# A mixture-of-experts kernel on one core: other rooms for three weights, the embedding gate in pieces of 256 columns, and the base added by VectorE

## The chip, the core and the metric

The kernel runs on one core of a Trainium2 chip. All data is float32. The metric is the device time in microseconds (us) of one execution, as the median of several; less is better. Inside the core TensorE multiplies matrices out of the on-chip memory (SBUF) into eight accumulation banks (PSUM, 128 rows of 512 float32 each), VectorE and ScalarE do the elementwise work, GpSimd (POOL) issues small loads, and SyncE (SP) issues the large loads, in the order of its program; the core's 16 DMA engines carry them.

## The reference, cut to what matters

Two blocks over 256 tokens of 1024 channels. The first mixes the tokens by four branches and normalises; then every token goes to the 4 best of 32 experts, and a gated embedding is added:

```python
x = _layernorm(DEEPNORM_ALPHA * x + mix, ln1_g, ln1_b, dt)
logits = x @ router_w + router_b          # top 4 of 32, softmax over them -> gate
# for each expert, on the tokens that picked it:
gu = xb @ w_gu[e] + b_gu[e]                # 1024 -> 2048
gate, up = min(gu[:, :1024], 7), clip(gu[:, 1024:], -7, 7)
y = ((up + 1) * gate * sigmoid(1.702 * gate)) @ w_down[e] + b_down[e]   # 1024 -> 1024
moe_out = sum of gate * y over a token's experts
ple = sigmoid(x @ ple_gate_w) * (p @ ple_proj_w)
x = _layernorm(DEEPNORM_ALPHA * x + moe_out + ple, ln2_g, ln2_b, dt)
```

The second block (attention over three scales, pooling, an output product) then runs on `x`; the change doesn't touch it.

## The kernel before, in words

The program has three stretches. The first block's mixing runs up to about 492 us of the profiled execution, the expert steps from there to about 1411 us, the second block after that.

**An expert step.** One step `i` takes 64 token slots (`CAP`) of one expert. On TensorE (`expert_step`, `pe`) it is: `gate_and_up(i)` with the product of the gathered tokens and `w_gu` in four quarters of 2 MB (L1482), and its bias (L1489); `scatter` (L1458), which adds the previous step's result, spread over the tokens, into the four banks `acc_bank`; `gather` of the next step's tokens (L1424); transposes (L1497, L1504, L1431); `down` with `w_down` in two halves of four rows (L1521). There are 32 steps here, one for each expert. The program writes steps 0 to 3 out, runs 4 to 7 in a loop, 8 to 23 in two loops that hold a piece of the embedding gate each step, 24 and 25, then 26 to 29 in a loop, and the last two written out. One `pe.matmul` of float32 shows as two MATMUL records in the profile.

**The weights.** An expert has 8 MB of `w_gu` and 4 MB of `w_down`, 12 MB together. `w_gu` has one room for each quarter: SP waits until TensorE has used a quarter (`gu_used`), and issues the next expert's (`expert_rows`, L629). The first half of `w_down` has two rooms, `expert_room(2)` for even steps and `more` for odd ones (`down_first`, L672). The second half has rows 0 to 2 in `expert_room(3)` or, for odd steps, in `extra`; row 3 lies in `expert_room(3)` for both, so its load (the second DMA of `down_second`, L677) waits until the step before has finished with the room (`y_full`). SP is one queue: a wait in it holds back every load behind it. For steps 4 and on (`expert_block`) the order is four quarters, first half, rows 0 to 2, wait, row 3. For steps 2 and 3 the halves of `w_down` come ahead of the quarters: `down_first(3)` waits for step 1's use of `more` (`down_used`), and the quarters of step 3 for step 2's.

**The embedding gate.** `PLEW` holds the 4 MB of `ple_gate_w` in the space of tensors that are dead by then. In each of steps 8 to 23, `embed(i, j)` (L1470) multiplies 8 x 128 rows by 128 columns into `x_bank`, ScalarE takes the sigmoid into `SGP` (L2029), and VectorE multiplies the piece of `base` (`p @ ple_proj_w`) by it (L2711). After step 23 VectorE adds `ALPHA * x1` to `base`. Ahead of step 26 `expert_bias` adds, for each of the four banks, `base` by a product with the identity (L1437) and the experts' biases weighted by the gates (`GTT` by `BD`, L1438).

**Ahead of the steps.** SP works through a list of units with a ring of three 2 MB slots; the last is `pp` (`ple_proj_w`, 1 MB), in the slot of `Wb A`. Then come expert 0's and 1's first weights and `PLEW` in two halves (L662, L664); expert 0's `expert_room(3)` waits for the use of `pp` (L666).

Of the kernel before, what the change touches and what calls it, by code (L numbers as in the profile page):

```python
# [220 lines left out]
def build(nc, ins, consts, outs):  # L221
    stack = ExitStack()
    with stack:
# [158 lines left out]
        GTT = room(at, T)[2 * EXPERTS:3 * EXPERTS]; at += T  # L382
# [4 lines left out]
        SGP = room(at, P); at += P  # L387
# [174 lines left out]
        def weights(name):  # L562
            return room(ring(unit_no(name)), *unit_source(name)[1])
# [34 lines left out]

        extra = CO[:, CONST["level64"][0]:CONST["level64"][0] + 3 * D].rearrange("p (k n) -> p k n", n=D)
# [25 lines left out]
        def _(sp):  # L625
# [5 lines left out]
            for n, name in enumerate(UNITS):  # L631
                if n >= 3:
                    sp.wait_ge(*unit_used(UNITS[n - 3]))
                src, _ = unit_source(name)
# [20 lines left out]
            ple_rows = ins["ple_gate_w"][0].rearrange("(k p) n -> p k n", p=P)  # L655
            sp.wait_ge(sig("merged"), 4)
            sp.dma_start(more[:, 1:4, :], expert_unit(1, 2)[0][:, 1:4, :]).then_inc(sig("odd_in_2"), 16)
            sp.wait_ge(*unit_used("out 0"))
# [15 lines left out]
            def down_second(e, odd, rows_, last=False):  # L674

                dst = extra if odd and rows_.start == 0 else expert_room(3)[:, rows_, :]
                sp.dma_start(dst, expert_unit(e, 3)[0][:, rows_, :]).then_inc(sig("last_row_in" if last else "odd_in_3" if odd else "expert_in_3"), 16)  # L677

            def expert_block(i, odd):
# [21 lines left out]
            down_second(1, True, slice(3, 4))  # L701
            down_second(2, False, slice(0, 3))
# [4 lines left out]
            def next_down_ahead(i, odd):  # L707

                sp.wait_ge(sig("down_used"), i)
                down_first(i + 1, not odd)  # L710
                sp.wait_ge(sig("y_full"), i)
                down_second(i % EXPERTS, odd, slice(3, 4))
                down_second(i + 1, not odd, slice(0, 3))

            next_down_ahead(2, False)
# [4 lines left out]
            sp.wait_ge(sig("y_full"), 3)  # L720
            down_second(3, True, slice(3, 4))
# [8 lines left out]
            for odd in range(2):  # L730
# [3 lines left out]
                down_second(EXPERTS - 2 + odd, odd, slice(0, 3))  # L734
                sp.wait_ge(sig("y_full"), before_two + (odd + 1))
                down_second(EXPERTS - 2 + odd, odd, slice(3, 4), last=odd == 1)
            sp.wait_ge(sig("ple_full"), 16)
# [87 lines left out]
        def _(pe):  # L825
            def unit(name):
                n = unit_no(name)
                pe.wait_ge(sig(f"unit_in_{n % 3}"), 16 * (n // 3 + 1))
                return weights(name)
# [622 lines left out]
            def scatter(tiles_=range(TT), first=False, counted=False):  # L1452


                for j in tiles_:
                    for half in range(2):
                        lo = CAP * half
                        mm = pe.matmul(acc_bank[2 * j + half][:, :], PTW[lo:lo + CAP, j * P:j * P + P], YSB[lo:lo + CAP, :],  # L1458
                                       start=first, stop=False, skip_group_check=True)
# [7 lines left out]
            def embed(i, j):  # L1467
# [39 lines left out]
            def down(i, odd, bank, h, last=False):  # L1507

                for u in range(2):
                    if odd:  # L1510
                        pe.wait_ge(sig(f"odd_in_{2 + u}"), (16 * i if last else 16 * i + 16) if u else 8 * i + 24)
                    else:
                        pe.wait_ge(sig(f"expert_in_{2 + u}"), 16 * i + 32 if u else 8 * i + 16)
                    for m in range(4):
                        w = expert_room(2 + u)[:, m, :]
                        if odd and 4 * u + m < 7:
                            w = extra[:, m, :] if u else more[:, m, :]
# [9 lines left out]
            def expert_step(i, tile, odd, before=None, down_now=True, embedded=False):  # L1527
# [1439 lines left out]
```

## Time and profile before

| | |
|---|---|
| median of 3 runs | 1730.97 us (1730.95 to 1731.19) |
| profiled execution, first to last instruction | span 1728.9 us; its own time with what lies around the span isn't on the page |
| TensorE busy | 1701.2 us, 98% |
| VectorE, ScalarE, GpSimd busy | 582.5, 265.1, 26.3 us |
| DMA | 540.52 MB, mean 313 GB/s |
| granted TensorE clock, mean | 0.999 of full speed |

How to read it: the page divides the span into 40 slices of 43.2 us and gives each engine's busy share of a slice in tenths; the DMA row does so for the 16 DMA engines, and the GB/s row says what they moved. The expert steps are slices 12 to 33. A row of the chain of waits is a piece of the chain that ended last, with the start, the length and what it was: a DMA in it means that the engine was held by that transfer, and its length runs from the issue.

### The profile page before, as it was taken

To read this page: it belongs to the slowest core of one execution; us is meant where nothing else is said; L and a number is where in the kernel's file an instruction comes from. 1 tells how busy PE (TensorE), PEld (TensorE's weight loads), DVE (VectorE), ACT (ScalarE), POOL (GpSimd) and SP (SyncE) were. 2 spreads that over 40 slices of the span, in tenths; PEclk is the share of its full clock that TensorE was granted. 3 is DMA by queue.
4 is the path that set the end of the run, shared out by engine and by line. 5 is a ranking of instruction groups with operands and counts; after the bars stand their busy time and mean duration, and the time that the engine had idled before them with its cause. 6 is when DMAs were issued, how large, how long until landed. Compare 5 with 4: busy or idle time off the path is not lost.

```text
span 1728.9 us, 24503 instructions
## 1 busy us (share of the span) xinstructions
PE 1701.2 (98%) x10237; PEld 1000.7 (58%) x10237; DVE 582.5 (34%) x1085; ACT 265.1 (15%) x455; POOL 26.3 (2%) x37
## 2 busy tenths in 40 slices
PE   9999999999999999999999999999999999999998
PEld 8787888888643433333333343433333338998885
DVE  4685368454331111111111111112121135544643
ACT  1323115002011111101010010101010122112211
POOL 1000000100000000000000000000000000000000
PEclk9999999999999999999999999999999999999999
DMA  9564332545799999999999999999999997443231
GB/s 343 196 257 159 146 123 100 174 164 195 265 405 426 418 425 426 428 427 428 428 428 428 426 428 427 429 426 428 427 429 426 430 394 272 188 154 147 98 141 48
DMA packets 64241, 540.52 MB, mean 313 GB/s; under 512 B 5416, under 2 KB 12360, under 8 KB 34724
## 3 DMA queue, kind: packets, MB, share of 16 engines
q1 hardware_dynamic: 58432, 528.42, 74.4%
q10 hardware_dynamic: 3956, 5.86, 1.2%
q0 software_dynamic: 1776, 5.10, 1.0%
q8 instruction: 63, 1.03, 0.2%
q14 instruction: 14, 0.11, 0.0%
HBM read 533.57 MB, written 5.78 MB: 312 GB/s over the span
## 4 chain that ended last, share of the span: by engine, by line
PE 92%; DMA 5%; DVE 2%; ACT 1%; issue 1%; SPq 0%; DVEq 0%; ACTq 0%
PE small L1482 24%; PE small L1521 12%; PE proj L854 10%; PE proj L1675 7%; PE proj L1038 5%; PE proj L1754 4%; PE proj L1458 3%; PE small L1424 3%; DMA arena<-in_expert_w_gu 3%; PE small L1470 2%; PE small L1117 2%; PE small L1489 2%; PE small L874 2%; PE proj L863 2%; PE small L1621 2%; PE small L1814 2%
## 5 line engine op out<-in xcount | busy, mean ns | idle before, releaser
L1482 PE MATMUL small<-arena 128*64 128x512 f32 x2048 | 446.7, 593 | 3.2 <-DMA arena<-in_expert_w_gu 1.9
L1482 PEld LDWEIGHTS small<-arena 128*64 128x64 f32 x2048 | 151.2, 137 | 282.8 <-issue 275.0
L1521 PE MATMUL small<-arena 128*64 128x512 f32 x1024 | 227.0, 595 | 8.3 <-ACT arena L2010 7.6
L2698 DVE TENSOR_SCALAR arena<-small 128x512 f32<-128x512 f32 x32 | 22.1, 692 | 535.0 <-PE small L1489 535.0
L854 PE MATMUL proj<-arena 128*128 128x256 f32 x832 | 182.9, 380 | 0.0
L854 PEld LDWEIGHTS proj<-arena 128*128 128x128 f32 x832 | 157.2, 190 | 21.8 <-issue 0.5
L1521 PEld LDWEIGHTS small<-arena 128*64 128x64 f32 x1024 | 74.3, 137 | 139.5 <-issue 138.5
L1675 PE MATMUL proj<-arena 128*128 128x128 f32 x1120 | 125.7, 275 | 0.5 <-ACT arena L2087 0.5
L1675 PEld LDWEIGHTS proj<-arena 128*128 128x128 f32 x1120 | 125.3, 192 | 0.7 <-ACT arena L2087 0.7
L2005 ACT ACTIVATE arena<-arena 128x512 f32<-128x512 f32 x32 | 20.2, 631 | 491.6 <-DVE arena L2698 491.6
L1835 ACT ACTIVATE arena<-proj 128x512 f32<-128x512 f32 (+2 forms) x72 | 41.6, 593 | 330.4 <-PE proj L854 130.1
L1038 PE MATMUL proj<-arena 128*128 128x256 f32 x384 | 87.2, 382 | 0.0
L1038 PEld LDWEIGHTS proj<-arena 128*128 128x128 f32 x384 | 71.4, 190 | 9.8
L1754 PE MATMUL proj<-arena 128*128 128x256 f32 x320 | 71.5, 381 | 0.5 <-DVE arena L2845 0.5
L1754 PEld LDWEIGHTS proj<-arena 128*128 128x128 f32 x320 | 59.9, 190 | 9.2 <-issue 1.0
L1458 PE MATMUL proj<-arena 64*128 64x512 f32 x256 | 63.6, 615 | 0.8 <-ACT arena L2045 0.8
L1424 PE MATMUL small<-arena 128*64 128x512 f32 x256 | 62.0, 605 | 0.0
L2711 DVE TENSOR_TENSOR arena<-arena 128x128 f32 x16 | 4.7, 292 | 168.2 <-ACT arena L2029 168.2
L2015 ACT ACTIVATE arena<-small 128x512 f32<-128x512 f32 x31 | 18.5, 598 | 208.9 <-PE small L1521 208.9
L2798 DVE TENSOR_TENSOR arena<-arena 128x1024 f32<-128x1024 f32 x40 | 49.0, 1225 | 3.8 <-DVE arena L2805 2.7
L1458 PEld LDWEIGHTS proj<-arena 64*128 64x128 f32 x256 | 22.1, 186 | 41.2 <-issue 41.0
L1424 PEld LDWEIGHTS small<-arena 128*64 128x64 f32 x256 | 15.5, 136 | 42.0 <-issue 41.8
(454 smaller groups left out, 1539.8 us busy)
## 6 DMA issues: line engine op xcount, KB each, us to landing
arena<-in_expert_w_gu SPq DMA_DIRECT2D x128, 2048.0 KB, 20.3
arena<-in_expert_w_down SPq DMA_DIRECT2D x31, 2048.0 KB, 27.9
arena<-in_expert_w_down SPq DMA_DIRECT2D x33, 1536.0 KB, 30.2
arena<-in_w_in_first SPq DMA_DIRECT2D x20, 2048.0 KB, 8.6
arena<-in_w_in SPq DMA_DIRECT2D x15, 2048.0 KB, 7.4
arena<-in_expert_w_down SPq DMA_DIRECT2D x33, 512.0 KB, 19.7
arena<-in_w_ada SPq DMA_DIRECT2D x6, 2048.0 KB, 12.0
arena<-in_w_branch SPq DMA_DIRECT2D x4, 2048.0 KB, 8.2
```

The costliest lines, as they stand in the source:

```text
L854: mm = pe.matmul(ps[:, m * T:m * T + T], lhs, XT[:, k, :], start=k == 0, stop=k == KD - 1)
L863: mm = pe.matmul(ps[:, :], XT[:, k, j * P:j * P + P], w[:, k, :], start=k == 0, stop=k == KD - 1)
L874: mm = pe.matmul(ps[:, m * T:m * T + T], w[:, k, (2 * i + m) * P:(2 * i + m + 1) * P], YT[b][:, k, :], start=k == 0, stop=k == KW - 1)
L1038: mm = pe.matmul(ps[:, m * T:m * T + T], w[:, k, quarter * P:quarter * P + P], XT[:, k, :], start=k == 0, stop=k == KD - 1)
L1424: mm = pe.matmul(bank[CAP * half:CAP * half + CAP, :], PICK[:, j, :], x1[:, j, half * W:half * W + W], start=j == 0, stop=j == 1, skip_gro ...
L1458: mm = pe.matmul(acc_bank[2 * j + half][:, :], PTW[lo:lo + CAP, j * P:j * P + P], YSB[lo:lo + CAP, :], start=first, stop=False, skip_group ...
L1482: mm = pe.matmul(bank[CAP * half:CAP * half + CAP, :], XG[:, k % 4, k // 4, :], w[:, k % 4, n * D + half * W:n * D + half * W + W], start= ...
L1521: mm = pe.matmul(bank[CAP * half:CAP * half + CAP, :], h[:, m, u, :], w[:, half * W:half * W + W], start=u == 0 and m == 0, stop=u == 1 an ...
L1675: mm = pe.matmul(split_bank(u, bank)[:, cols], lhs, rhs, start=first and m == 0 and k == 0, stop=k == 3, skip_group_check=True)
L1754: mm = pe.matmul(ps[:, m * T:m * T + T], w[:, k, (2 * b + m) * P:(2 * b + m + 1) * P], HT[:, k, :], start=k == 0, stop=k == KD - 1)
L1835: act.activation(dst, v, func).then_inc(sig("proj_out"), 1)
L2798: do(TTn(w[dst], w[a], w[b], op), "split_weights")
```

## The change

- `pp` gets a room outside the ring (`FREE`) and a signal of its own, and is loaded without a wait; its place in the ring stays empty. So expert 0's second half of `w_down` is loaded as soon as `Wb A` has been used.
- `last_row`, 4 KB wide per partition at `FREE + 2 * D`, holds row 3 of the second half for odd steps. The wait for `y_full` between rows 0 to 2 and row 3 goes; an even step's second half is one DMA of 2 MB. Expert 1's row 3 is loaded ahead of the steps.
- `PLEW` is loaded in four parts, two of them as soon as the branches are merged.
- `embed` takes 256 columns, in the odd steps 9 to 23: eight pieces. `SGP` is twice as wide.
- `expert_bias` keeps only the product of `GTT` and `BD`, and stands in step 1 behind `gate_and_up(1)`, with `start=True`; the scatter behind it adds.
- VectorE adds `base` into the four banks after step 25's copy of `PTW`, and TensorE waits for that ahead of step 26.

```diff
-        SGP = room(at, P); at += P
+        GTT, SGP = room(at, T)[2 * EXPERTS:3 * EXPERTS], room(at, T); at += T
+            return room(FREE if name == "pp" else ring(unit_no(name)), *unit_source(name)[1])
+        last_row = room(FREE + 2 * D, D)
...
+                src, _ = unit_source(name)
+                if name == "pp":
+                    sp.dma_start(weights(name), src).then_inc(sig("pp_in"), 16)
+                    continue
                 if n >= 3:
                     sp.wait_ge(*unit_used(UNITS[n - 3]))
...
+                    sp.dma_start(last_row, expert_unit(1, 3)[0][:, 3, :]).then_inc(sig("odd_in_3"), 16)
...
+            sp.wait_ge(*unit_used("Wb A"))
+            sp.dma_start(expert_room(3), expert_unit(0, 3)[0]).then_inc(sig("expert_in_3"), 16)
             sp.wait_ge(sig("merged"), 4)
             sp.dma_start(more[:, 1:4, :], expert_unit(1, 2)[0][:, 1:4, :]).then_inc(sig("odd_in_2"), 16)
+            ple_part(2)
+            ple_part(6)
...
             expert_rows(0, 1, 0)
-            sp.dma_start(PLEW[:, 0:4, :], ple_rows[:, 0:4, :]).then_inc(sig("ple_in"), 16)
+            ple_part(0)
             sp.wait_ge(sig("x1_done"), 2)
-            sp.dma_start(PLEW[:, 4:8, :], ple_rows[:, 4:8, :]).then_inc(sig("ple_in"), 16)
-            sp.wait_ge(*unit_used("pp"))
-            sp.dma_start(expert_room(3)[:, 0:3, :], expert_unit(0, 3)[0][:, 0:3, :]).then_inc(sig("expert_in_3"), 16)
-            sp.dma_start(expert_room(3)[:, 3:4, :], expert_unit(0, 3)[0][:, 3:4, :]).then_inc(sig("expert_in_3"), 16)
+            ple_part(4)
...
+            def down_second(e, odd, last=False):
+                src = expert_unit(e, 3)[0]
+                if not odd:
+                    sp.dma_start(expert_room(3), src).then_inc(sig("expert_in_3"), 16)
+                    return
+                sp.dma_start(extra, src[:, 0:3, :]).then_inc(sig("odd_in_3"), 16)
+                sp.dma_start(last_row, src[:, 3, :]).then_inc(sig("last_row_in" if last else "odd_in_3"), 16)
...
                 sp.wait_ge(sig("down_used"), i - 1)
                 down_first(e, odd)
                 sp.wait_ge(sig("y_full"), i - 1)
-                down_second(e, odd, slice(0, 3))
-                sp.wait_ge(sig("y_full"), i)
-                down_second(e, odd, slice(3, 4))
+                down_second(e, odd)
...
-                    pe.matmul(acc_bank[2 * j + half][:, :], ident, base[:, j, half * W:half * W + W], start=False, stop=False, skip_group_check=True)
-                    pe.matmul(acc_bank[2 * j + half][:, :], GTT[:, j * P:j * P + P], BD[:, half * W:half * W + W], start=False, stop=False, skip_group_check=True)
+                    pe.matmul(acc_bank[2 * j + half][:, :], GTT[:, j * P:j * P + P], BD[:, half * W:half * W + W], start=True, stop=False, skip_group_check=True)
...
-                    mm = pe.matmul(x_bank[:, 0:P], XT[:, k, j * P:j * P + P], PLEW[:, k, bass.ds((i % 8) * P, P)], start=k == 0, stop=k == KD - 1)
+                    mm = pe.matmul(x_bank[:, 0:T], XT[:, k, j * P:j * P + P], PLEW[:, k, bass.ds((2 * n % 8) * P, T)], start=k == 0, stop=k == KD - 1)
...
                     if before == 1:
                         pe.wait_ge(sig("proj_out"), proj_no("pp 3") + 1)
+                        for j in range(TT):
+                            expert_bias(j)
...
-            pe.wait_ge(sig("ple_mul"), 18)
-            for j in range(TT):
-                expert_bias(j)
+            pe.wait_ge(sig("ple_mul"), 10)
...
+            with dve.Fori(24, 26) as i:
+                expert_step(i)
+            dve.wait_ge(sig("ptw_full"), 27)
+            for j in range(TT):
+                for half in range(2):
+                    bank = acc_bank[2 * j + half]
+                    do(TTn(bank[:, :], bank[:, :], base[:, j, half * W:half * W + W], ALU.add))
+            dve.nop().then_inc(sig("ple_mul"), 1)
+            with dve.Fori(26, before_two + 1) as i:
+                expert_step(i)
```

## Rows read from the trace of the kernel before

**Rows 1.** The page: busy tenths and GB/s of the DMA engines in 40 slices.

```profile
DMA  9564332545799999999999999999999997443231
GB/s 343 196 257 159 146 123 100 174 164 195 265 405 426 418 425 426 428 427 428 428 428 428 426 428 427 429 426 428 427 429 426 430 394 272 188 154 147 98 141 48
```

**Rows 2.** Busy time by stretches: stretch, us, engines' busy us (instructions), clock, DMA share, GB/s.

```profile
655.22:682.57 27.35, 27.07 (x133) 9.71 (x130) 4.38 (x11) 4.30 (x6) 0.00 (x0) 1.00 1.01 427
...
857.17:886.65 29.48, 29.19 (x148) 11.32 (x146) 4.67 (x12) 3.29 (x6) 0.00 (x0) 1.00 1.01 427
...
495.90:1400.00 904.10, 892.16 (x4351) 336.06 (x4346) 144.58 (x360) 106.94 (x178) 0.00 (x0) 1.00 1.01 426
```

**Rows 3.** Waits of TensorE, 485 to 1415 us: who, for whom, us, times, longest.

```profile
PE small L1482 <- DMA arena<-in_expert_w_gu: 1.9, 2, 1.2
```

**Rows 4.** The chain of waits, expert steps: start us, length us, what.

```profile
1195.74 24.38 DMA arena<-in_expert_w_gu
...
1341.86 25.29 DMA arena<-in_expert_w_gu
...
1372.27 24.32 DMA arena<-in_expert_w_down
```

**Rows 5.** The page's groups: products of 128 rows by 256 columns.

```profile
L1038 PE MATMUL proj<-arena 128*128 128x256 f32 x384 | 87.2, 382 | 0.0
```

**Rows 6.** The chain again: eight products of 256 and of 128 columns, and one of L1438.

```profile
332.43 3.46 PE proj L1038 x16
...
737.27 1.98 PE small L1470 x16
...
1238.49 1.05 PE proj L1438 x2
```

**Rows 7.** VectorE in order of time: an addition that reads a bank.

```profile
441.62 0.69 DVE L2170 TENSOR_TENSOR arena<-small,arena 128x512 f32<-128x512 f32 x1 [2.39 <-PE small L874]
```

**Rows 8.** TensorE in order of time: the first use of GpSimd's router loads.

```profile
472.81 0.60 PE L1394 MATMUL proj<-arena 128*128 128x128 f32 x4
```

**Rows 9.** The page's DMA issues: the last of those loads, KB, us to landing.

```profile
arena<-in_p POOLq DMA_DIRECT2D x1, 256.0 KB, 8.9
```

**Rows 10.** SP's issues in order of time: start us, length us, line, what, count.

```profile
542.68 0.33 SPq L672 DMA_DIRECT2D arena<-in_expert_w_down  x1
546.11 1.88 SPq L677 DMA_DIRECT2D arena<-in_expert_w_down  x2
549.54 10.63 SPq L629 DMA_DIRECT2D arena<-in_expert_w_gu  x4
573.32 0.33 SPq L677 DMA_DIRECT2D arena<-in_expert_w_down  x1
576.97 10.55 SPq L629 DMA_DIRECT2D arena<-in_expert_w_gu  x4
```

**Rows 11.** L629, the four quarters of expert 1: issue length, first and last start, landing.

```profile
L629 SPq DMA_DIRECT2D arena<-in_expert_w_gu x4: 327/328/328, 496.0 to 506.3; - x4
...
DMA to landing us min/median/max: 7.2/9.4/11.6
```

**Rows 12.** L629, the quarters of expert 4.

```profile
L629 SPq DMA_DIRECT2D arena<-in_expert_w_gu x4: 333/338/351, 577.0 to 587.2; - x4
...
DMA to landing us min/median/max: 8.8/11.1/13.3
```

**Rows 13.** L629, the quarters of expert 5.

```profile
L629 SPq DMA_DIRECT2D arena<-in_expert_w_gu x4: 332/333/333, 604.1 to 614.4; - x4
...
DMA to landing us min/median/max: 11.5/13.7/15.9
```

**Rows 14.** L629, the quarters of expert 30.

```profile
L629 SPq DMA_DIRECT2D arena<-in_expert_w_gu x4: 327/333/339, 1331.6 to 1341.9; - x4
...
DMA to landing us min/median/max: 20.9/23.1/25.3
```

**Rows 15.** Busy time by stretches: TensorE's longest wait for a load.

```profile
1365.00:1368.00 3.00, 1.76 (x10) 0.41 (x8) 0.00 (x0) 0.00 (x0) 0.00 (x0) 1.00 1.01 431
```

More of the change, by code:

```diff
@@ L700, in _ @@
             sp.wait_ge(sig("y_full"), 1)
-            down_second(1, True, slice(3, 4))
-            down_second(2, False, slice(0, 3))
+            down_second(2, False)
             for u in range(2):
@@ L706, in _ @@
                     expert_rows(2, u, half)
[L707 to L715, printed above, removed]
+            sp.wait_ge(sig("down_used"), 2)
+            down_first(3, True)
+            sp.wait_ge(sig("y_full"), 2)
+            down_second(3, True)
             for u in range(2):
@@ L733, in _ @@
                 sp.wait_ge(sig("y_full"), before_two + odd)
[L734 to L737, printed above, removed]
+                down_second(EXPERTS - 2 + odd, odd, last=odd == 1)
+            sp.wait_ge(sig("ple_full"), 8)
             sp.dma_start(ln2g, ins["ln2_g"][0].partition_broadcast(P)).then_inc(sig("ln2_loaded"), 16)
@@ L827, in unit @@
                 n = unit_no(name)
+                if name == "pp":
+                    pe.wait_ge(sig("pp_in"), 16)
+                    return weights(name)
                 pe.wait_ge(sig(f"unit_in_{n % 3}"), 16 * (n // 3 + 1))
@@ L1450, in _, with scatter @@
             idle_filled()
-            def scatter(tiles_=range(TT), first=False, counted=False):
+            def scatter(tiles_=range(TT), counted=False):
                 for j in tiles_:
@@ L1458, in scatter @@
                         mm = pe.matmul(acc_bank[2 * j + half][:, :], PTW[lo:lo + CAP, j * P:j * P + P], YSB[lo:lo + CAP, :],
-                                       start=first, stop=False, skip_group_check=True)
+                                       start=False, stop=False, skip_group_check=True)
                         if counted:
@@ L1512, in down @@
                     else:
-                        pe.wait_ge(sig(f"expert_in_{2 + u}"), 16 * i + 32 if u else 8 * i + 16)
+                        pe.wait_ge(sig(f"expert_in_{2 + u}"), 8 * i + 16)
                     for m in range(4):
                         w = expert_room(2 + u)[:, m, :]
-                        if odd and 4 * u + m < 7:
-                            w = extra[:, m, :] if u else more[:, m, :]
+                        if odd:
+                            w = more[:, m, :] if u == 0 else extra[:, m, :] if m < 3 else last_row
                         if last and 4 * u + m == 7:
@@ L1525, in down, with expert_step @@
                 mm.then_inc(sig("y_full"), 1)
-            def expert_step(i, tile, odd, before=None, down_now=True, embedded=False):
+            def expert_step(i, odd, before=None, down_now=True, embedded=None, piece=None):
                 gate_and_up(i)
@@ L2015, in y_copied, with expert_step @@
                 act.activation(YSB, bank[:, :], ACT.Copy).then_inc(sig("y_ready"), 1)
-            def expert_step(i, embed, down_now=True):
+            def expert_step(i, piece=None, down_now=True):
                 sigmoid_of_gate(i)
@@ L2025, in expert_step @@
                     y_copied(i, y_bank)
-                if embed:
-                    act.wait_ge(sig("ple_full"), i - 7)
-                    act.wait_ge(sig("ple_mul"), i - 7)
-                    act.activation(SGP, x_bank[:, 0:P], ACT.Sigmoid).then_inc(sig("ple_sig"), 1)
+                if piece is not None:
+                    act.wait_ge(sig("ple_full"), piece - 3)
+                    act.wait_ge(sig("ple_mul"), piece - 3)
+                    act.activation(SGP, x_bank[:, 0:T], ACT.Sigmoid).then_inc(sig("ple_sig"), 1)
             with act.Fori(0, 8) as i:
-                expert_step(i, False)
-            with act.Fori(8, 24) as i:
-                expert_step(i, True)
+                expert_step(i)
+            with act.Fori(4, 12) as n:
+                expert_step(2 * n)
+                expert_step(2 * n + 1, n)
             act.wait_ge(sig("total_ready"), 1)
@@ L2678, in _, with expert_step @@
             LINKS = 3
-            def expert_step(i, tile, e=None, last=False):
+            def expert_step(i, e=None, last=False, piece=None):
                 link = [0]
@@ L2707, in expert_step @@
                 assert link[0] == LINKS
[L2708 to L2710 removed]
+                if piece is not None:
+                    n, tile = piece
+                    dve.wait_ge(sig("ple_sig"), n - 2)
+                    v = base[:, tile, bass.ds((2 * n % 8) * P, T)]
                     TTn(v, v, SGP, ALU.mult).then_inc(sig("ple_mul"), 1)
             with dve.Fori(0, 8) as i:
[L2714 removed]
+                expert_step(i)
             for j in range(TT):
[L2716 to L2724 removed]
+                with dve.Fori(4 * j + 4, 4 * j + 8) as n:
+                    expert_step(2 * n)
+                    expert_step(2 * n + 1, piece=(n, j))
+            dve.wait_ge(sig("ple_mul"), 9)
+            do(STT(base, x1, ALPHA, base, ALU.mult, ALU.add))
+            before_two = dve.value_load(total[0:1, 0:1], min_val=EXPERTS - 3, max_val=EXPERTS * T // CAP - 3)
+            with dve.Fori(24, 26) as i:
+                expert_step(i)
+            dve.wait_ge(sig("ptw_full"), 27)
[5 more added lines that the diff above has]
+            with dve.Fori(26, before_two + 1) as i:
+                expert_step(i)
+            expert_step(before_two + 1, EXPERTS - 2)
+            expert_step(before_two + 2, EXPERTS - 1, last=True)
             dve.wait_ge(sig("y_full"), before_two + 3)
```

67 lines of the change are left out of this document (24 added, 43 removed).

## The prediction

> **What bounds the kernel now.** I read the page's slices first: from slice 13 to 32, inside the expert steps, the DMA engines stand at 9 tenths and 418 to 430 GB/s, which no slice before or behind reaches [rows 1]. TensorE is at 98% on the same page, so the question is which of the two sets the end of the expert steps. The stretches say how close they are: a plain step takes TensorE 27.35 us, one with a piece of the embedding gate 29.48 us, and from 495.9 to 1400 us the loads run at 426 GB/s without a break worth the name [rows 2]. Expert 1's four quarters land at 496.0 + 7.2 = 503.2 to 506.3 + 11.6 = 517.9 us [rows 11], so 2 MB take 14.7 / 3 = 4.9 us and an expert's six units 29.4 us. That is 2.05 us more than a plain step and as much as one with a piece. The lag shows it: the fourth quarter lands 13.3 us after its issue for expert 4, 15.9 us for expert 5 and 25.3 us for expert 30 [rows 12 to 14]. A quarter's room is used again 27.35 - 3.4 = 23.9 us later (3.4 us is the spacing of the four issues, 10.3 / 3 [rows 11]). So TensorE is caught twice, for 1.9 us in all [rows 3], and the chain goes through just those loads, 24.38, 25.29 and 24.32 us long, the last of them the last unit but two [rows 4]. The load stream sets the end of the expert steps, and TensorE would come only about 2 us earlier. Work taken from TensorE inside the steps is worth no more than that; what counts is when the stream starts, what it carries, and where it stands idle.
>
> **TensorE's work.** A piece costs 29.48 - 27.35 = 2.13 us, of which 1.98 are products [rows 2, 6]; 16 pieces make 34.1. Eight products of 256 columns take 3.46 us elsewhere [rows 5, 6], with the same 0.15 beside them 3.6; eight pieces make 28.9, so 5.2 us go. The four products of `base` go: 4 x 1.05 = 4.2 us, at the price of the L1438 product of the same 512 columns [rows 6]. Together 9.4 us off TensorE. Worth nothing by itself: TensorE waits for loads instead. With 29.4 us of loads against (27.35 + 30.95) / 2 = 29.15 us of work, the lag now grows by 0.5 us in a pair of steps in the embedding stretch; I expect waits from about step 17 on, and 2 us a step from step 24 on.
>
> **The bias products in step 1.** The other four products, 4 x 1.05 = 4.2 us, stand in step 1 behind its quarters. All that TensorE does from there on is 4.2 us later, and so are SP's loads that wait for it: the first half for expert 3 at 546.9 instead of 542.7, its second half at 550.3, its quarters from 553.7 to 564.1, and expert 4's first quarter at 581.2 instead of 577.0 [rows 10, 12]. Behind expert 3's last quarter SP has nothing to issue until then: today only the row at 573.3 [rows 10], and with the change that row has gone out with its half. After expert 1's last quarter at 517.9 come twelve units, experts 2 and 3, by about 517.9 + 12 x 4.9 = 576.7 us, with the small gaps of a queue this short perhaps 580. So the stream stands idle for 3 to 5 us where it hardly does today. Expert 4's first quarter lands today at 577.0 + 8.8 = 585.8 [rows 12]. With the change it finds an empty queue: 581.2 plus 7.2, the shortest that a quarter shows [rows 11], to 8.8; I take 7.4, near the first, since nothing is in flight ahead of it: 588.6. Expert 5's first quarter then lands 29.4 later at 618.0, against 604.1 + 11.5 = 615.6 today [rows 13]: +2.4 us, between +2.2 and +3.8. From there on more than 20 us of loads queue up, nothing closes the gap again, and the end of the steps moves by as much.
>
> **Rooms and the joined load.** The row of expert 1 (0.5 MB, 1.2 us) leaves the steps. It comes off ahead of the idle stretch, so it only lengthens that: 0; were there no idle stretch, -1.2. The wait for `y_full` that goes held SP for some 12 us in each step, with 10 to 20 us of loads in the queue: 0 too. An even step's second half is one load of 2 MB. From expert 5 to 30 the first quarters land 1331.6 + 20.9 - 615.6 = 736.9 us apart, 29.48 a step, 0.08 more than six units [rows 13, 14]; over 25 steps 2.0 us. If all of it is the split, half of it goes (even steps): between 0 and -1.0; I take -0.7.
>
> **The early loads.** `pp`, expert 0's second half and half of `PLEW` go out some 20 to 40 us earlier. They don't start the stream earlier: expert 1's first quarter is issued when TensorE has used expert 0's, at 496.0, and lands in the shortest time there is [rows 11], so nothing lies ahead of it today. 0. They pass GpSimd's router loads in the DMA engines: 5.5 MB, 13.5 us. The last of these lands 8.9 us after its issue [rows 9], an issue before 450 us; even behind all 13.5 it is there by about 472.4, and TensorE asks at 472.8 [rows 8]. 0, with little to spare in that worst case; if it is passed, each us is one.
>
> **VectorE's additions.** Four of 0.69 us [rows 7], 2.8 to 3 us, while TensorE runs step 25's `down`. The wait ahead of step 26, behind which that step's first products stand on TensorE, should find them done. If it doesn't, up to 3 us of TensorE, which by then waits for loads by more: 0. Behind VectorE's additions stands its selection for step 26, wanted a gate-and-up product later. At the end of the steps SP reaches the second block's first loads some 8 us earlier; their users wait for the last `down`: 0, at best -0.5.
>
> **Sum.** +2.4 - 0.7 = +1.7 us. The profiled span of 1728.9 becomes 1730.6, and the median of 1730.97, which is 2.1 over that span, 1732.7 us. About 0.2% (3.5 us) is what a measurement here tells from no change, so this is within it.
>
> **Rivals.** First, TensorE decides after all, because the stream would run faster once more is queued: 9.4 us and the 1.9 us of waits go, 1719.7. For it speaks TensorE's 98%; against it, that the stream runs at 427 GB/s in plain steps and in those with a piece alike [rows 2]. By the Trainium skill ("DMA: Bandwidth & Descriptors", Specifications) the fabric's ceiling is 435 GB/s, which by an estimate would give the steps 904 x 8 / 435 = 17 us of room, while its limit for the memory of one core, 358 GB/s, is passed by this trace's 427; the sum goes by the trace.
>
> Second, the idle stretch doesn't come, because the loads of experts 2 and 3 are late enough to fill it: then the row (-1.2) and the joined loads (-1.0) are left, 1728.8. Against it stands the count above: they would have to take 4 us more than at 4.9 a unit.
>
> Third, slower: loads into a short queue land in 8.8 us, as expert 4's first does today although it is issued early enough [rows 12], and joining gives nothing: +3.8, 1734.8. It decides from a landing of 8.5 us on for that one load (the shift is the landing less 5.0). For it speaks that row; against it 7.2 [rows 11].
>
> Fourth, slower: the clock. TensorE will stand still for about 2 us in each of steps 24 to 30, where its longest wait for a load today is 1.2 us [rows 3], around which the granted clock stays at 1.00, the 2.4 GHz level [rows 15]. Should it fall to 1.2 GHz in the last steps, a quarter's 3.4 us would double, and the part behind the last load can't hide it: 3.4 to 7 us, 1736 to 1740. The Trainium skill ("TensorE: Matmul & The Clock Gate", Part 1) says that an idle TensorE is put back to half clock; by that rule more and longer waits speak against this change, by the rows of today such a wait costs nothing.
>
> **How the numbers follow.** The forecast with its own bounds (1729.5 to 1734.4) 0.60; no idle stretch 0.14; the long landing 0.12; the clock 0.04; TensorE decides, wholly or in part, 0.10. The first two are within 0.2%, the next two slower, the last faster: same 0.74, slower 0.16, faster 0.10. The range takes in the first three but for the edge of the third: 1728.0 to 1735.5.
>
> **What would show it.** Right: expert 4's first quarter is issued near 581.2 and lands near 588.6, with some us of idle DMA engines ahead of it; expert 5's lands near 618; later first quarters stay 1 to 3 us behind those of today; TensorE's waits for expert loads grow from 1.9 to some 10 us; eight pieces of about 3.5 us. Wrong: those first quarters land earlier than today, or a late step's load lag falls below that of today while TensorE hardly waits; a wait of VectorE's additions ahead of step 26; a clock below 1.00 in the late steps; a first step that begins later than 492 us.

## The result, and the profile after

| | before | changed |
|---|---|---|
| median of 20 runs each, taken side by side | 1731.01 us (1730.35 to 1732.60) | 1734.82 us (1732.63 to 1736.94) |
| span of the profiled execution | 1728.9 us | 1731.0 us (this run 1732.80) |

The ratio is 1.0022, with a 95% interval of 1.0016 to 1.0028: slower by just over 0.2%, 3.8 us. The forecast was 1732.7 us. The 20 times of the changed kernel don't scatter, they lie in three groups, and the granted clock of TensorE over the whole span goes with them:

```
group (us)          runs   mean granted clock
1732.6 to 1733.0      6    1.000
1734.5 to 1734.8      5    0.998 to 0.999
1736.2 to 1736.9      9    0.997
```

The profiled run is one of the first group. Its rows therefore show the change without what sets the other 14 runs apart; that part came out only in the experiments.

The page's DMA rows of the changed kernel, over its 40 slices:

```profile
DMA  9563332555979999999999999999999996443231
GB/s 343 195 257 159 146 122 100 175 165 207 362 309 409 391 427 428 428 427 429 428 428 429 427 429 429 429 427 428 428 427 429 428 413 258 182 160 147 98 139 51
```

Counted from 0, slices 16 to 31 carry 427 to 429 GB/s, before 426 to 430 [rows 1]; slice 12 has fallen from 426 to 409 and slice 13 from 418 to 391. Stretches of the changed kernel (us, busy us of PE, PEld, DVE, ACT and POOL, granted clock, DMA share, GB/s): the idle stretch, the whole of the expert steps, the late ones:

```profile
578.50:581.50 3.00, 3.00 (x16) 1.22 (x14) 0.00 (x0) 0.47 (x1) 0.00 (x0) 1.00 0.04 16
495.90:1400.00 904.10, 884.77 (x4206) 328.74 (x4204) 145.51 (x356) 105.53 (x170) 0.00 (x0) 1.00 1.00 424
1185.00:1395.00 210.00, 198.06 (x944) 68.23 (x940) 35.67 (x85) 20.53 (x34) 0.00 (x0) 1.00 1.01 428
```

And the first of these stretches in the kernel before:

```profile
578.50:581.50 3.00, 3.00 (x16) 1.22 (x14) 0.00 (x0) 0.00 (x0) 0.00 (x0) 1.00 0.92 365
```

The 16 DMA engines go from 0.92 to 0.04 busy there while TensorE is busy all the time. It isn't the only pause. Here are 545 to 560 us, where the loads of expert 3 go out, and the whole of 530 to 645 us, the kernel before first in each pair:

```profile
545.00:560.00 15.00, 15.00 (x74) 5.88 (x74) 0.00 (x0) 1.88 (x2) 0.00 (x0) 1.00 1.02 429
545.00:560.00 15.00, 15.00 (x74) 6.03 (x72) 0.00 (x0) 1.88 (x2) 0.00 (x0) 1.00 0.96 368
...
530.00:645.00 115.00, 114.28 (x553) 44.08 (x551) 19.65 (x49) 17.84 (x25) 0.00 (x0) 1.00 1.00 422
530.00:645.00 115.00, 114.31 (x542) 44.46 (x538) 17.53 (x44) 17.20 (x24) 0.00 (x0) 1.00 0.97 406
```

Against 427 GB/s, the first pause is worth (427 - 368) x 15 / 427 = 2.1 us of the stream. Over the 115 us the changed kernel falls short of the one before by 16 x 115 / 427 = 4.3 us; 1.2 us of that is expert 1's row, which it no longer carries there, so about 3.1 us is time lost.

TensorE's work in the steps falls by 7.4 us (892.16 in [rows 2], 884.77 here) and the end comes later.

Issue length, first and last issue, and landing of the four quarters of experts 4, 5 and 30 in the changed kernel, beside [rows 12 to 14]:

```profile
L629 SPq DMA_DIRECT2D arena<-in_expert_w_gu x4: 332/338/351, 580.7 to 590.9; - x4
DMA to landing us min/median/max: 7.3/9.5/11.7
...
L629 SPq DMA_DIRECT2D arena<-in_expert_w_gu x4: 333/333/333, 607.9 to 618.1; - x4
DMA to landing us min/median/max: 10.8/13.1/15.3
...
L629 SPq DMA_DIRECT2D arena<-in_expert_w_gu x4: 328/333/339, 1331.4 to 1343.7; - x4
DMA to landing us min/median/max: 23.3/25.2/25.7
```

The first quarters land at 588.0, 618.7 and 1354.7 us; before they landed at 585.8, 615.6 and 1352.5. SP's issues of the changed kernel in that stretch, beside [rows 10]: nothing stands between expert 3's last quarter and expert 4's first, which are both in the one group of eight.

```profile
546.42 0.33 SPq L681 DMA_DIRECT2D arena<-in_expert_w_down  x1
549.85 0.33 SPq L689 DMA_DIRECT2D arena<-in_expert_w_down  x1
550.24 0.42 SPq L690 DMA_DIRECT2D arena<-in_expert_w_down  x1
553.29 37.97 SPq L629 DMA_DIRECT2D arena<-in_expert_w_gu  x8
```

TensorE's waits for expert loads, beside [rows 3], and four rows of its chain of waits: bias (L1492) and `base` products (L1441) of step 1, the scatter behind them (L1461), a piece of 256 columns (L1473), then the first and the last of the seven quarters that the chain goes through:

```profile
PE small L1485 <- DMA arena<-in_expert_w_gu: 9.4, 11, 1.4
```

```profile
532.72 1.02 PE small L1492 x8
533.74 3.63 PE proj L1441 x8
537.37 1.92 PE proj L1461 x8
...
768.33 3.65 PE small L1473 x16
...
962.27 23.82 DMA arena<-in_expert_w_gu
...
1343.69 25.70 DMA arena<-in_expert_w_gu
```

VectorE's four additions ahead of step 26:

```profile
1231.71 2.89 DVE L2733 TENSOR_TENSOR proj<-proj,arena 128x512 f32<-128x512 f32 x4
```

### The profile page after: what moved, and what is told of

Read it like the earlier page. It is cut to its first block, busy times and chain, and to the rows that moved or that the text cites. A ratio compares the mean times of both kernels' runs of the same rounds, so it can differ in the third digit from the quotient of the medians.

```text
span 1731.0 us, 24012 instructions
## 1 busy us (share of the span) xinstructions
PE 1696.4 (98%) x10101; PEld 994.3 (57%) x10101; DVE 583.5 (34%) x1081; ACT 263.5 (15%) x447; POOL 26.3 (2%) x37
## 4 chain that ended last, share of the span: by engine, by line
PE 86%; DMA 10%; DVE 2%; ACT 1%; issue 1%; DVEq 0%; SPq 0%; ACTq 0%
PE small L1485 21%; PE proj L858 10%; PE small L1524 10%; DMA arena<-in_expert_w_gu 10%; PE proj L1678 7%; PE proj L1042 5%; PE proj L1757 4%; PE proj L1461 3%; PE small L1428 3%; PE small L1473 2%; PE small L1121 2%; PE small L878 2%; PE proj L867 2%; PE small L1624 2%; PE small L1817 2%; PE small L1352 2%
## 5 line engine op out<-in xcount | busy, mean ns | idle before, releaser
L1461 PE MATMUL proj<-arena 64*128 64x512 f32 x256 | 63.6, 615 | 0.8 <-ACT arena L2049 0.8
L1461 PEld LDWEIGHTS proj<-arena 64*128 64x128 f32 x256 | 22.1, 186 | 41.2 <-issue 41.0
```

## The experiments

Each was timed beside the kernel before, whose median was 1731.27, 1730.87 and 1731.35 us in the three batches; the ratios are to it. "Step 1's bias products" are the four products of `GTT` and `BD` of L1441.

**The changed kernel again**, unaltered (after_again).

> The changed kernel unaltered, as the control of this set and to catch a profile of a longer run. The twenty runs lie in three groups, near 1732.8, 1734.6 and 1736.5 us, with mean granted clocks of 1.000, 0.998 and 0.997. Theory A (two causes): a fixed +2 us over the kernel before, from the idle stretch of the load stream near 580 us, and +1.8 us for each fall of TensorE's clock, which comes in the late steps where TensorE waits about 2 us for a load in each. Expected: the same three groups, and in a profile of a longer run one or two stretches at half clock behind such a wait, between about 1190 and 1410 us. Theory B (rival): the groups are something of the chip that has nothing to do with the waits (a length of the load stream, the start); then the half-clock stretches lie elsewhere or the kernel before shows the groups too.

Measured: 1734.55 us (1732.87 to 1736.58, 11 runs), ratio 1.0018 [1.0009, 1.0028]. The groups come again in another set of runs: 3 runs at 1732.9 to 1733.1, 6 at 1734.4 to 1734.9, 2 at 1736.5 to 1736.6. The 33 runs of the kernel before beside them reach from 1730.3 to 1732.9, but none has a mean clock under 0.999.

**Step 1's bias products back ahead of step 26** (bias_late).

```diff
                     if before == 1:
                         pe.wait_ge(sig("proj_out"), proj_no("pp 3") + 1)
-                        for j in range(TT):
-                            expert_bias(j)
-                    scatter()
+                    scatter(first=before == 1)      # start=True in step 1's scatter
...
             pe.wait_ge(sig("ple_mul"), 10)
+            for j in range(TT):
+                expert_bias(j)
```

In the changed kernel `GTT` shares a room with `SGP`, so at that place the products read the gate's sigmoid instead: their time is the same, the biases in the result are not the reference's.

> The changed kernel with the four bias products back ahead of step 26. Theory A: expert 4's first quarter is issued near 577 again, the idle stretch near 580 goes, and with it 2.2 us; the earlier row of expert 1 (-1.2) and the joined loads (-0.9) are left, so the first quarters of the late experts land 2 to 3.5 us earlier than in the changed kernel and 1 to 2 us earlier than before; time without a clock fall 1729.5 to 1731, with one 1.8 more. Rival C: moving the bias products matters by what it does to TensorE late (4.2 us back there), not by the loads: then expert 5's first quarter lands within 0.5 us of the changed kernel's 618.7.

Measured: 1729.36 us (1729.14 to 1729.82, 11 runs), ratio 0.9988 [0.9979, 0.9997], one group. Experts 4 and 5 in this kernel, as above:

```profile
L629 SPq DMA_DIRECT2D arena<-in_expert_w_gu x4: 333/336/352, 577.2 to 587.4; - x4
DMA to landing us min/median/max: 7.3/9.6/11.8
...
L629 SPq DMA_DIRECT2D arena<-in_expert_w_gu x4: 333/333/333, 604.3 to 614.6; - x4
DMA to landing us min/median/max: 10.8/13.0/15.4
```

Expert 5's first quarter lands at 615.1 instead of 618.7, and the time is 3.4 us below the changed kernel's first group. So these four products alone, at this place, cost some 3.5 us even without any fall of the clock. And the clock did fall here, right behind the products, which run at full clock from 1234.85 to 1238.5 at their new place (stretches as above):

```profile
1230.00:1238.40 8.40, 8.40 (x32) 2.89 (x28) 1.19 (x5) 0.60 (x1) 0.00 (x0) 1.00 0.99 423
1238.50:1241.80 3.30, 3.30 (x9) 0.98 (x10) 0.00 (x0) 0.00 (x0) 0.00 (x0) 0.50 1.04 442
```

There it cost nothing, since TensorE waits for loads anyway. The kernel before has the same four products near this place, but with a product of all 128 rows ahead of each, and its clock stays up over all eight:

```profile
1237.40:1245.80 8.40, 8.40 (x20) 2.33 (x18) 0.00 (x0) 0.60 (x1) 0.00 (x0) 1.00 1.01 427
```

**The waits of the late steps filled** (late_steps_filled): two products of 512 columns ahead of the fourth quarter of `gate_and_up`, steps 26 to 30.

```diff
             def gate_and_up(i, filled=0):
                 for k in range(KD):
+                    if k == 6:
+                        for _ in range(filled):
+                            pe.matmul(x_bank[:, :], ident, CO[:, 0:W], start=True, stop=True)
```

> The changed kernel with two idle products of 512 columns (about 2.1 us) ahead of the fourth quarter in steps 26 to 30, where TensorE waits for the load anyway. Theory A: the waits there shrink from 1 to 1.4 us to under 0.5, the load stream is untouched, the clock stays at 1.00 in all or nearly all runs, and the time is that of the shortest group, 1732.8 (+-0.4), so 2 us under the changed kernel's median. Theory B: the three groups stay and the median stays near 1734.8. Theory D: TensorE's work counts at the end after all: 1735 to 1737.

Measured: 1735.23 us (1733.18 to 1737.11), ratio 1.0021 [1.0012, 1.003]. The waits for expert loads shrink to 1.7 us and the three groups stay, each 0.4 to 0.9 us higher: waiting TensorE is not their cause. Its profiled run is one of the long ones (span 1735.1), and the stretches show where the clock was at 0.50, its 1.2 GHz level:

```profile
530.00:535.90 5.90, 5.90 (x28) 2.03 (x24) 1.65 (x4) 0.63 (x1) 0.00 (x0) 1.00 1.02 439
536.00:542.70 6.70, 6.70 (x12) 1.84 (x10) 1.01 (x2) 0.00 (x0) 0.00 (x0) 0.50 1.01 430
...
1240.00:1370.00 130.00, 128.51 (x592) 44.52 (x590) 17.61 (x46) 12.66 (x21) 0.00 (x0) 1.00 1.01 428
```

TensorE in order of time in that run (start, length, operation, tiles):

```profile
532.95 1.09 PE L1495 MATMUL small<-arena 32*64 32x512 f32 x8
533.97 5.24 PE L1441 MATMUL proj<-arena 32*128 32x512 f32 x8
539.14 3.78 PE L1461 MATMUL proj<-arena 64*128 64x512 f32 x8
```

Each x8 is four products of the program. Eight in a row, the bias of the gate-and-up product (L1495) and the bias products, use 32 of the 128 rows, then the scatter's four use 64. The bias products took 5.24 us instead of 3.69 (the same view of the changed kernel; its chain of waits, without the overlap, has 3.63) and the scatter 3.78 instead of 1.99: 3.3 us lost. Expert 4's first quarter was issued at 584.35 instead of 580.7, 3.65 us later, and in the changed kernel the third group lies 3.7 us above the first.

**The delay alone in the kernel before** (before_delayed): four products of the whole 128 rows where the changed kernel has its bias products.

```diff
                     if before == 1:
+                        for _ in range(4):
+                            pe.matmul(x_bank[:, :], ident, CO[:, 0:W], start=True, stop=True)
                         pe.wait_ge(sig("proj_out"), proj_no("pp 3") + 1)
```

> The kernel before with four idle products of 512 columns (4.2 us) in step 1 behind its quarters, nothing else. It does alone what the moved bias products do to SP's queue. Theory A: expert 4's first quarter is issued near 581.1 and lands near 588.4, the load engines stand idle for some 3 us ahead of it, expert 5's first lands 2 to 3 us later than before, and the time is +2 to +3 us, 1733 to 1734. Rival E: TensorE's 4.2 us are absorbed, since its waits for loads are at the end; no change within 0.5 us.

Measured: 1734.95 us (1734.12 to 1735.73), ratio 1.0021 [1.0012, 1.003], one group, no fall of the clock. Expert 4's first quarter:

```profile
L629 SPq DMA_DIRECT2D arena<-in_expert_w_gu x4: 333/336/352, 581.2 to 591.4; - x4
DMA to landing us min/median/max: 7.9/10.2/12.4
```

The delay alone, with none of the rest, makes the kernel slower: +3.7 us, more than either theory had. Its first quarter lands at 589.1, 3.3 us late, where the changed kernel's lands at 588.0. The stretch of 115 us in this run:

```profile
530.00:645.00 115.00, 114.31 (x542) 44.64 (x540) 17.53 (x44) 17.21 (x24) 0.00 (x0) 1.00 0.99 410
```

That is 12 GB/s less than before with the same loads, 12 x 115 / 427 = 3.2 us of the stream. The first pause is there too: 368 GB/s over 545 to 560 us.

**Step 1's products made whole** (dense_bias); the biases of the down product are left out.

```diff
-                    pe.matmul(acc_bank[2 * j + half][:, :], GTT[:, j * P:j * P + P], BD[:, half * W:half * W + W], start=True, ...
+                    pe.matmul(acc_bank[2 * j + half][:, :], ident, CO[:, 0:W], start=True, ...
```

> The changed kernel with the four bias products of step 1 (32 rows by 128, 512 columns) replaced by four products of the identity (128 rows) into the same banks; the experts' down biases are left out of the result. TensorE's instructions and their lengths stay the same. Theory F: the clock falls not for the late waits but at the bias products, which use 32 of 128 rows for 5.3 us in a row with L1492 ahead of them; a profile showed 0.50 from 536.0 to 542.7 us, in step 1. Each half of such a stretch delays TensorE and with it SP's queue, 1.8 us. Expected: one group alone, near 1732.9, no clock under 1.00 in step 1. Rival G: the clock falls at any lull of that length or for the start=True products as such: three groups as before, median near 1734.6.

Measured: 1732.94 us (1732.70 to 1733.37, 11 runs), ratio 1.0012 [1.0003, 1.0021], one group. Same place, same count, same columns, four times the rows: the second and third group are gone. The values differ as well (the identity and constants), so rows and values are not told apart. TensorE in its profiled run:

```profile
532.44 1.09 PE L1492 MATMUL small<-arena 32*64 32x512 f32 x8
533.46 3.70 PE L1441 MATMUL proj<-arena 128*128 128x512 f32 x8
537.09 1.99 PE L1461 MATMUL proj<-arena 64*128 64x512 f32 x8
```

**The delay in the kernel before, with thin products** (before_delayed_thin), the other half of the same test.

```diff
+                        for n in range(4):
+                            pe.matmul(x_bank[:, :], GTT[:, n // 2 * P:n // 2 * P + P], BD[:, n % 2 * W:n % 2 * W + W], start=True, stop=True)
```

> The kernel before with a delay of 4.2 us in step 1 as in before_delayed (which gave one group, 1734.1 to 1735.7, and no fall of the clock), but made of the products of GTT and BD (32 rows) into a bank that is overwritten later. Theory F: now groups again, near 1734.9, 1736.7 and 1738.5, median 1.8 us or more over before_delayed, and in a profile of a longer run a stretch at 0.50 from about 536 us. Rival G (rows don't matter): the one group of before_delayed, 1734.9 (+-0.5).

Measured: 1735.92 us (1734.43 to 1738.63, 6 runs), ratio 1.0031 [1.0019, 1.0043]: 2 runs at 1734.4 to 1734.6 (clock 0.999), 3 at 1735.9 to 1736.1 (0.998 to 0.999), 1 at 1738.6 (0.997). With whole products 11 runs of this kernel made one group; with thin ones the groups are there, 1.5 and 4.1 us apart from the first. The median is only 1.0 us above before_delayed's, where 1.8 or more were expected, and six runs are few. The profiled run is of the first group, so no trace shows a fall in this kernel.

**Step 1's bias products ahead of step 8** (bias_ahead_of_8): as bias_late, but `expert_bias(0)` and `(1)` stand behind `two_steps(4, 8)`, before a piece of the gate is written over `GTT`. Everything is computed.

> The changed kernel with the four bias products moved from step 1 to ahead of step 8, where some 15 to 20 us of loads are queued, and the scatter of step 1 starting the banks again; everything is computed. Theory A+F: SP's queue isn't held back in steps 2 to 4, expert 4's first quarter is issued near 577 and lands near 584.5, a fall of the clock costs TensorE 1.7 to 3.4 us that the load stream hides; one group, 1729.1 to 1729.8, so 1.6 to 2 us under the kernel before and 5 under the changed one. Rival H: the place doesn't matter, only that the products are thin: 1732 to 1735.

Measured: 1729.32 us (1729.07 to 1729.88, 11 runs), ratio 0.9992 [0.9983, 1.0001]. Three runs had a clock of 0.997 and three 0.998, and the shortest of all (1729.07) is one of those at 0.997: here a fall costs nothing. The stretch of the gap, and TensorE's waits:

```profile
578.50:581.50 3.00, 3.00 (x17) 1.21 (x15) 0.00 (x0) 0.00 (x0) 0.00 (x0) 1.00 0.80 333
```

```profile
PE small L1485 <- DMA arena<-in_expert_w_gu: 7.6, 9, 1.3
```

**Rooms and loads alone** (rooms_only): the kernel before with `pp` and `last_row` in their own rooms, the joined second half, `PLEW` in four parts; TensorE's work as it was.

```diff
+            return room(FREE if name == "pp" else ring(unit_no(name)), *unit_source(name)[1])
+        last_row = room(FREE + 2 * D, D)
...
                 sp.wait_ge(sig("y_full"), i - 1)
-                down_second(e, odd, slice(0, 3))
-                sp.wait_ge(sig("y_full"), i)
-                down_second(e, odd, slice(3, 4))
+                down_second(e, odd)
```

> The kernel before with the rooms and loads of the change alone (pp, last_row, the joined second half, PLEW in four parts); pieces of 128 columns, base by TensorE and the bias ahead of step 26 as before. Theory A: the rooms are worth -1.2 (expert 1's row) and -0.9 (joined loads), and TensorE's 9.4 us are worth nothing, so 1729.0 to 1729.8, the same as bias_ahead_of_8 within 0.4. Rival I: the rooms are worth nothing and the 2 us of bias_late come from TensorE's shorter work: 1730.8 to 1731.5.

Measured: 1729.26 us (1728.98 to 1729.54, 11 runs), ratio 0.9991 [0.9982, 1.0], on the chip of bias_ahead_of_8 and equal to it. Some of a gap is left in it: over 575 to 585 us it carries 328 GB/s, bias_late 329, the changed kernel 259. TensorE waits for loads once:

```profile
PE small L1487 <- DMA arena<-in_expert_w_gu: 0.8, 1, 0.8
```

All that the change gives is in the rooms and loads. Fewer products add 6.8 us of waits (7.6 less 0.8) and no time.

**The wide pieces alone** (wide_pieces_only): the kernel before with eight pieces of 256 columns, `SGP` in the unused room.

```diff
-        SGP = room(at, P); at += P
+        SGP = room(FREE, T)
...
-                    mm = pe.matmul(x_bank[:, 0:P], ..., PLEW[:, k, bass.ds((i % 8) * P, P)], ...)
+                    mm = pe.matmul(x_bank[:, 0:T], ..., PLEW[:, k, bass.ds((2 * n % 8) * P, T)], ...)
```

> The kernel before with the embedding gate in eight pieces of 256 columns in the odd steps, and nothing else of the change. It takes 5 us of work from TensorE. Theory A: worth nothing, since TensorE waits for loads by as much more: 1730.5 to 1731.3, the same as before within 0.4, and TensorE's waits for expert loads go from 2 to about 7 us. Rival K: it is worth its 5 us or a part: under 1730.

Measured: 1730.99 us (1730.53 to 1732.34, 11 runs), ratio 0.9998 [0.9989, 1.0007]. The waits grow from 1.9 to 3.6 us, less than expected:

```profile
PE small L1482 <- DMA arena<-in_expert_w_gu: 3.6, 5, 1.3
```

**Expert 4's `w_down` ahead of its quarters** (down_4_ahead): if the gap is a queue with nothing to issue, a load that is free to go should fill it.

```diff
+            sp.wait_ge(sig("down_used"), 3)
+            down_first(4, False)
+            sp.wait_ge(sig("y_full"), 3)
+            down_second(4, False)
+            ...                                     # expert 4's four quarters, then expert_block(5, True)
-            with sp.Fori(4, before_two + 1, 2) as i:
+            with sp.Fori(6, before_two + 1, 2) as i:
```

> The changed kernel, bias products left in step 1, with one change of SP's order: expert 4's two halves of w_down are issued ahead of its quarters (as for experts 2 and 3), when step 2 has used its own near 574 and 577.5 us. Theory A: the queue then has 4 MB to carry while TensorE is late, the idle stretch near 580 is filled, all of expert 4 has landed by about 610 instead of 613.8, so 3 to 4 us less: 1729.0 to 1730.0 where the clock doesn't fall. The clock falls in step 1 as before; it still delays the loads of expert 3 near 547 us, so groups stay, 0 to 1.8 us apart. Rival J: the loss isn't the idle stretch but the later hand-over of rooms as such, which this order doesn't change: 1732.9 and the same groups.

Measured: 1733.08 us (1731.21 to 1734.87, 11 runs), ratio 1.0011 [1.0002, 1.002]. Three groups again (2 runs at 1731.2 to 1731.6, 6 at 1732.6 to 1733.3, 3 at 1734.6 to 1734.9), each 1.4 to 1.8 us below its like in the changed kernel, where 3 to 4 were expected. Stretches:

```profile
536.90:540.20 3.30, 3.30 (x9) 1.18 (x8) 0.00 (x0) 0.00 (x0) 0.00 (x0) 0.50 1.03 442
546.50:549.30 2.80, 2.80 (x16) 1.10 (x14) 0.00 (x0) 0.00 (x0) 0.00 (x0) 1.00 0.45 94
578.50:581.50 3.00, 3.00 (x17) 1.21 (x14) 0.00 (x0) 1.88 (x2) 0.00 (x0) 1.00 1.00 421
609.00:610.50 1.50, 1.50 (x10) 0.65 (x8) 0.00 (x0) 0.00 (x0) 0.00 (x0) 1.00 0.76 186
```

The gap at 580 is full. The pause at 546.5 is the one that the changed kernel has too, deeper here: this run (span 1730.7) is of the middle group, and the clock had fallen once, at 536.9 in step 1. The pause at 609, where SP waits for the room of expert 5's first quarter, is new: 351 GB/s over 603 to 613 us, against 429 in the changed kernel. So of the 3.9 us that 259 GB/s over 575 to 585 us were worth there, 1.8 have moved, and 2.1 us are gained, near the 1.4 to 1.8 measured.

**Both: bias products ahead of step 8 and expert 4's `w_down` first** (ahead_of_8_down_4_ahead), the two diffs above together.

> bias_ahead_of_8 with expert 4's halves issued ahead of its quarters too. Expert 4's first quarter finds the queue empty there as well (issued 577.2, landed 584.5 after a last landing of 578.5, and all of expert 4 by about 610). Theory A: all of it lands by 578.5 + 6 x 4.9 = 607.9, so 2 to 2.5 us less than bias_ahead_of_8: 1726.8 to 1727.4, one group. Rival J: 1729.3.

Measured: 1727.69 us (1727.29 to 1728.79, 11 runs), ratio 0.9979 [0.997, 0.9988], faster than both kernels with everything computed, though short of what was hoped. Its profiled run has one fall of the clock too, at 713 us, beginning in the bias products at their new place (709.8 to 713.9), without being longer. No gap is left at 580:

```profile
578.50:581.50 3.00, 3.00 (x16) 1.21 (x14) 0.00 (x0) 0.00 (x0) 0.00 (x0) 1.00 0.98 415
```

## Why the prediction was right, and where it was not

**What bounds.** Right. 9.4 us of products less were forecast and 7.4 measured, and they turned into waits (1.9 to 9.4 us, as forecast some 10). The waits came later and shorter than forecast, in 11 pieces of 0.3 to 1.4 us from step 25 on, some 1.6 us a step instead of 2. The rooms_only run, with none of TensorE's savings, is as fast as bias_ahead_of_8, which has them. The rival in which TensorE decides is refuted.

**The idle stretch.** Right in size, and in the place that it named: expert 4's first quarter was forecast issued at 581.2 and landed at 588.6; it was 580.7 and 588.0. With 7.3 us to landing, the rival of the long landing (8.8) falls. Expert 5's landing, forecast at 618.0 (+2.4), came at 618.7 (+3.1): it followed expert 4's by 30.7 us and not by 29.4. By expert 30, with the joined loads, 2.2 are left of it, a change of -0.9 where -0.7 was forecast. What the prediction didn't see is the first pause, at 546 to 549 us, where expert 3's loads go out late; it allowed for it only as small gaps of a short queue.

The row was forecast at nothing if there is an idle stretch, -1.2 if not. It is worth something in between: bias_late and rooms_only have no bias products in step 1 and still a gap at 576 to 580 us, and their expert 5 lands only 0.4 to 0.5 us earlier than before. Another 0.7 to 0.9 comes from there to expert 30, as the joined loads should give. Their medians are 1.9 and 1.6 us lower than before; the remaining 0.3 to 0.7 us are not accounted for. The second rival (1728.8, no idle stretch) wanted 2.2.

**The sum.** +1.7 was forecast. The group without a fall lies at 1732.8, 1.8 above the kernel before. That so little is between them is in part luck: the idle stretch cost 0.7 more by expert 5, the joined loads gave 0.2 more, and 0.4 went behind expert 30. Luck it is, too, that the median lies in the range: its upper part was there for the long landing (1734.8), which didn't come.

**The step that failed: the bias products in step 1**, put at four products of 1.05 us with no term for the clock. At full clock they take 3.63 us, less than the 4.2. The price was read off the very same product of 32 rows, but where each one stands behind a product of all 128 rows and the clock stays at 1.00 (1237.4 to 1245.8 us before). Here they stand in a row. In some runs TensorE's clock falls to half in them or right behind them (14 of 20 by the groups, as the trace of late_steps_filled shows it for one such run), and TensorE, and behind it every load that waits for a room, comes 1.8 or 3.7 us later still, where the queue runs empty. The median is 1734.82 rather than 1732.7 through this: without the thin bias products dense_bias has one group at 1732.94, and before_delayed_thin, which puts them into the kernel before, gets groups. Whether it is the 32 rows as such, or the values multiplied, these runs don't separate. The fourth rival was the clock, with a chance of 0.04, but at another place and for another reason: it wanted TensorE to stand still in steps 24 to 30, and there the clock is 1.00 in the rows of the changed kernel (1185 to 1395 us), waits of up to 1.4 us and all. The Trainium skill ("TensorE: Matmul & The Clock Gate", Part 1) ties the clock to how busy the engine has been. Here the rows call TensorE busy up to the fall and all through it (530.0 to 542.7 us in late_steps_filled), so its busy time in the trace doesn't foretell the fall. Why one run falls and the next does not, the runs don't show.

**Pieces.** Eight pieces save 3.7 us, not 5.2: the chain shows 3.65 for one, the forecast had 3.6 with all that is beside it, and a step with a piece takes 3.8 us more than one without. Of no account for the end.

**VectorE's additions, the early loads.** The additions took 2.89 us where 2.8 to 3 were forecast, and the chain doesn't pass through them; rooms_only, which has the early loads, is faster than before. Both cost nothing that a run shows.

**Left open.** before_delayed cost 3.7 us, of which the stream's two pauses give 3.2. Its first quarter took 7.9 us to land rather than 7.3; expert 3's last row, which in that kernel still comes late, was in flight until 1.7 us after the quarter's issue, but that this is the reason is not shown.

## What to carry to other kernels

Where a load stream is the bound, a few us of compute are free almost everywhere and cost their full length in the steps where the queue runs empty, so place moved work by where the queue is deep: the same four products cost some 3.5 us in step 1 and nothing ahead of step 8 or 26. Look for pauses in stretches of a few us, at every load that waits for the moved work, and not only at the one expected. A product's price holds for the company in which it was read: the 32-row products ran at full clock between products of 128 rows and, in some runs, brought half clock when they stood in a row; keep such a row out of stretches in which a transfer waits for TensorE. When the times of one kernel fall into groups, look at the clock of each group before explaining the median.

## What the runs showed of the hardware that was not expected

- The granted clock fell to 0.50 while TensorE was busy without a break, in or right behind four products of 32 rows in a row (late_steps_filled, 536.0 to 542.7 us; down_4_ahead, 536.9 to 540.2; bias_late, 1238.5 to 1241.8). In 22 runs with 128-row products in that place (dense_bias, before_delayed) no such groups appeared, and no run of the kernel before, where these products and 128-row ones take turns, has a mean clock under 0.999 in the three batches (88 runs). The scatter behind them went from 1.99 to 3.78 us.
- A load of 2 MB into an empty queue landed in 7.3 us, as expert 1's does (7.2 [rows 11]); in before_delayed, with 0.5 MB in flight ahead of it, expert 4's took 7.9.
- The stream lost 4.3 us against the kernel before over 530 to 645 us (406 against 422 GB/s), 1.2 of it bytes not carried, while TensorE was busy for 114.3 of the 115 us in both kernels.
